# One core, a two-part transformer block: fillers, norm banks, token-wise last tiles, router, last expert and narrow value tiles

**Trace summary.** How to read it: one execution, slowest core, us unless ns; L and a number is a source line. 1 busy time by engine, 2 the same in 40 slices (tenths; PEclk the granted TensorE clock), 3 DMA queues, 4 the chain that set the end, 5 groups by cost and what they waited for, 6 DMA issues and landing times.

```text
span 1967.1 us, 33208 instructions
## 1 busy us (share of the span) xinstructions
PE 1893.8 (96%) x12988; PEld 1649.6 (84%) x12988; DVE 1175.3 (60%) x1615; ACT 1134.3 (58%) x1544; POOL 779.3 (40%) x348
## 2 busy tenths in 40 slices
PE   7999989999999999999999999999989999999997
PEld 7999878888887899989777888888878778888885
DVE  2222474766454122254123888988964688898897
ACT  4443556444454544343364777777764567777775
POOL 6888676530058788868673000000047400000000
PEclk9999999999999999999999999999999999999999
DMA  6545434210024555445447799999734479998992
GB/s 246 177 189 189 146 135 150 108 66 3 3 108 171 189 191 190 178 145 193 150 155 287 305 345 345 353 341 349 292 130 170 165 301 340 356 353 342 347 353 101
DMA packets 59314, 425.70 MB, mean 216 GB/s; under 512 B 6576, under 2 KB 7088, under 8 KB 8112
## 3 DMA queue, kind: packets, MB, share of 16 engines
q1 hardware_dynamic: 58032, 419.02, 56.9%
q10 hardware_dynamic: 1152, 4.85, 0.7%
HBM read 422.79 MB, written 1.05 MB: 215 GB/s over the span
## 4 chain that ended last, share of the span: by engine, by line
PE 90%; DVE 5%; ACT 3%; issue 1%; POOL 1%; DMA 0%; SPq 0%; ACTq 0%; DVEq 0%; POOLq 0%
PE ps L738 22%; PE ps L764 19%; PE ps L1322 11%; PE ps L1281 7%; PE ps L1283 7%; PE ps L1282 7%; PE ps L1017 7%; PE ps L1269 2%; PE ps L1304 1%; PE ps L784 1%; POOL w_low L695 1%; PE ps L926 1%; ACT w_high L1516 1%; ACT arena L1540 0%; PE ps L839 0%
## 5 line engine op out<-in xcount | busy, mean ns | idle before, releaser
L695 POOL TENSOR_TENSOR w_low<-ring,w_high 128x1024 fp32r<-128x1024 f32 x312 | 768.6, 2474 | 665.6 <-ACT w_high L1516 664.6
L1516 ACT ACTIVATE w_high<-ring 128x1024 fp32r<-128x1024 f32 x480 | 504.1, 1060 | 461.2 <-PE ps L764 203.8
L2493 DVE TENSOR_TENSOR w_low<-arena,w_high 128x1024 fp32r<-128x1024 f32 x312 | 373.3, 1222 | 35.4 <-ACT w_high L1516 32.1
L738 PE MATMUL ps<-x_high,w_high 128*128 128x256 f32 x1272 | 365.7, 287 | 6.5 <-DVE x_low L2019 6.5
L738 PE MATMUL ps<-x_low,w_high 128*128 128x256 f32 x1272 | 359.8, 283 | 0.0
L738 PE MATMUL ps<-x_high,w_low 128*128 128x256 f32 x1272 | 359.7, 283 | 0.0
L1516 ACT ACTIVATE w_high<-arena 128x1024 fp32r<-128x1024 f32 x312 | 323.6, 1060 | 58.9 <-PE ps L1283 42.0
L1281 PE MATMUL ps<-w_high,x_high 128*128 128x512 f32 x640 | 253.4, 396 | 3.3 <-DVE x_low L2575 2.8
L738 PEld LDWEIGHTS ps<-x_high,w_high 128*128 128x128 f32 x1272 | 243.7, 192 | 10.7 <-issue 7.9
L1283 PE MATMUL ps<-w_high,x_low 128*128 128x512 f32 x640 | 249.5, 390 | 0.0
L1282 PE MATMUL ps<-w_low,x_high 128*128 128x512 f32 x640 | 248.9, 389 | 0.0
(11 more groups left out here) (322 smaller groups left out, 2373.9 us busy)
## 6 DMA issues: line engine op xcount, KB each, us to landing
ring<-in_stream SPq DMA_DIRECT2D x240, 1024.0 KB, 4.8
arena<-in_stream SPq DMA_DIRECT2D x156, 1024.0 KB, 5.9
arena<-in_gains ACTq DMA_DIRECT2D x4, 512.0 KB, 4.0
con<-in_consts ACTq DMA_DIRECT2D x1, 1280.0 KB, 7.3
con<-in_consts SPq DMA_DIRECT2D x1, 1248.0 KB, 13.7
x<-in_x SPq DMA_DIRECT2D x2, 512.0 KB, 4.2
arena<-in_gate_bias ACTq DMA_DIRECT2D x1, 1024.0 KB, 4.6
out_dram<-arena SPq DMA_DIRECT2D x2, 512.0 KB, 2.7
```

What stands on the lines that cost most here:

```text
L695: nc.gpsimd.tensor_tensor(w_low[:, t % AHEAD, :], slot(SLOT[t // 2])[:, t % 2 * TW:t % 2 * TW + TW], w_high[:, t % AHEAD, :].bitcast(F32), ...
L738: mm = pe.matmul(dst, wp[rows, t % AHEAD, w], xp[rows, x0 + k, :], start=(k == 0 and n == 0), stop=(k == k_tiles - 1 and n == 2))
L1516: nc.scalar.activation(w_high[:, t % AHEAD, :], slot(SLOT[c])[:, t % 2 * TW:t % 2 * TW + TW], ACT.Copy)\
L2493: nc.vector.tensor_tensor(w_low[:, t % AHEAD, :], slot(SLOT[c])[:, t % 2 * TW:t % 2 * TW + TW], w_high[:, t % AHEAD, :].bitcast(F32), ALU. ...
```

**Timings so far.**

| | value |
|---|---|
| device time, median of 3 | 1970.94 us |
| profiled execution: its time / its span | 1968.87 us / 1967.1 us |
| granted TensorE clock, mean of the span | 0.993 |
| PE busy | 1893.8 us (96%) |
| chain that ended last, PE's share | 90% (DVE 5%, ACT 3%, issue 1%, POOL 1%) |
| POOL, w_low of a 128x1024 tile | 312 times, mean 2474 ns |
| ACT, w_high of a 128x1024 tile (from the ring) | 480 times, mean 1060 ns |
| DVE, w_low of a 128x1024 tile (from the arena) | 312 times, mean 1222 ns |
| fillers (`busy`, L784) | 116 matmuls of 128x256 f32, median 378 ns |

**Task.**

```
x += 0.5 * swiglu(norm(x))             # ffn1
x += mixer(norm(x))                    # mix: dilated attention (its values: dil_v) + rwkv, gated merge @ w_o
x += 0.5 * swiglu(norm(x));  x = norm(x)               # ffn2
x += retention(norm(x))                # ret
x += moe(norm(x))                      # moe0: router, 16 experts (1024 -> 512 -> 1024), 2 of one group per token
x += moba_attention(norm(x))           # moba
x += moe(norm(x));  return norm(x)     # moe1, final

def hier_moe(t):
    g = top1(softmax(t @ w_rg + b_rg));  e = top2((t @ w_re)[g] + b_re);  w = softmax(e)
    y += (silu(t @ w_gate[e]) * (t @ w_up[e]) * w * g_prob) @ w_down[e]
```

**Modification.** It does nine things. In ffn1 the eight fillers on a loaded table become twelve on a memset tile of ones, and wait for no load; the first weight tile has a transfer and a semaphore of its own, and the identity another. The transposes of a norm go to alternating banks, and `x_high`/`x_low` are waited for tile by tile, with the product that reads `x_low` third. The last two tiles (four in rwkv_out) of a row accumulation are run for token half 0 and then for token half 1. The merge of the mixer is done in quarters. The router's matmuls run over banks as they arrive, and the first expert starts when half of its gathered tokens are there. The last expert's gate and up come ahead of the down of the one before it, its down runs by column halves, and so does the scatter. The value tiles of the dilated attention are split over 768 of 1024 columns. Two tile splits and two evacuations of the rwkv stage are moved in the instruction order.

```diff
-    return order + [(UNITS - 1, 4), (UNITS - 1, 5)]
+    return order + [(last, 0), (last, 1), (last, 2), (last, 3), (last - 1, 4), (last - 1, 5), (last, 4), (last, 5)]
...
+        def norm_part(name, k):
+            if name in ("moe0", "moe1"):
+                return norm_banks(name)[k // 2][:, k % 2 * T:k % 2 * T + T]
+            return norm_banks(name)[k % 4][:, k // 4 * T:k // 4 * T + T]
...
+        def columns(t):
+            return AQ if 2 * START["dil_v"] <= t < 2 * START["dil_v"] + 8 else TW
...
-            sp.dma_start(con[:, 0:KEPT], consts[:, 0:KEPT]).then_inc(tables_loaded, 16)
-            sp.dma_start(ring[:, 0, :], stream[0]).then_inc(landed[0], 16)
+            sp.dma_start(con[:, 0:KEPT], consts[:, 0:KEPT]).then_inc(ident_loaded, 16)
             sp.dma_start(par[:, :], params).then_inc(tables_loaded, 16)
+            sp.dma_start(ring[:, 0, 0:TW], stream[0][:, 0:TW]).then_inc(first_tile, 16)
+            sp.dma_start(ring[:, 0, TW:CH], stream[0][:, TW:CH]).then_inc(landed[0], 16)
...
-                    if arriving is not None and k % 2 == 0:
-                        pe.wait_ge(x_low_ready, arriving + k + 2)
+                    if arriving is not None:
+                        pe.wait_ge(x_high_ready, arriving + k + 1)
...
-                    for n, (wp, xp) in enumerate(((w_high, x_high), (w_high, x_low), (w_low, x_high))):
+                    for n, (wp, xp) in enumerate(((w_high, x_high), (w_low, x_high), (w_high, x_low))):
+                        if arriving is not None and n == 2:
+                            pe.wait_ge(x_low_ready, arriving + k + 1)
...
+                apart = 2 * n - by_token
+                for j, toks in [(j, (0, 1)) for j in range(apart)] + \
+                        [(j, (tok,)) for tok in range(NT) for j in range(apart, 2 * n)]:
...
-                busy({"ffn1": 8, "ret": 14, "moba": 2}.get(name, 5), wk[3])
+                if name != "ffn1":
+                    busy({"ret": 14, "moba": 2}.get(name, 5), wk[3])
+                order = range(KT) if name in ("moe0", "moe1") else (0, 4, 1, 5, 2, 6, 3, 7)
...
-                    for f in range(2):
-                        add_rows(2 * c + f, hid_high[:, q, f, :], hid_low[:, q, f, :], first and f == 0,
-                                 last and f == 1, ACC[name], D, turn)
+                    for toks in ((0,), (1,)) if last else ((0, 1),):
+                        for f in range(2):
+                            add_rows(2 * c + f, hid_high[:, q, f, :], hid_low[:, q, f, :], first and f == 0,
+                                     last and f == 1, ACC[name], D, turn, toks)
...
             def s_ffn1():
-                pe.wait_ge(tables_loaded, 32)
+                pe.wait_ge(ones_ready, 1)
+                for _ in range(12):
+                    pe.matmul(wk[3][:, 0:2 * P], ones[:, 0:P], ones, start=True, stop=True)
+                pe.wait_ge(ident_loaded, 16)
...
-                accumulate("rwkv_out", START["rwkv_out"], 4, pairs_ready=z_low)
-                for tok in range(NT):
-                    pe.wait_ge(merge_done, tok + 1)
-                    for k in range(KT):
+                accumulate("rwkv_out", START["rwkv_out"], 4, pairs_ready=z_low, by_token=4)
+                for quarter in range(4):
+                    tok = quarter // 2
+                    pe.wait_ge(merge_done, quarter + 1)
+                    for k in range(quarter % 2 * 4, quarter % 2 * 4 + 4):
...
-                pe.wait_ge(turned_by_act, 2 * l + 2)
-                pe.wait_ge(turned_by_dve, 2 * l + 2)
-                for tok in range(NT):
-                    for k in range(KT):
+                for k in range(KT):
+                    if k % 2 == 0:
+                        pe.wait_ge((turned_by_act, turned_by_dve)[k // 2 % 2], 2 * l + k // 4 + 1)
+                    for tok in range(NT):
...
-                        pe.wait_ge(picked_low, 2 * (BLOCKS * l + b) + 2)
+                        pe.wait_ge(picked_low, 2 * (BLOCKS * l + b) + (2 if u else 1))
...
+                def down_by_half(u):
+                    pe.wait_ge(expert_low, UNITS * l + u + 1)
+                    high, low = turned_hidden(x_high, u), turned_hidden(x_low, u)
+                    for half in range(2):
+                        cols = slice(half * 512, half * 512 + 512)
+                        for part in range(4):
...
-                turn(UNITS - 1)
-                down(UNITS - 1, range(4))
+                gate(LAST, [0, 1])
+                turn(LAST - 1)
+                gate(LAST, [2, 3])
+                pe.wait_ge(expert_low, UNITS * l + LAST)
+                up(LAST, range(4))
+                down(LAST - 1, [0, 1])
+                turn(LAST)
+                down(LAST - 1, [2, 3])
+                down_by_half(LAST)
                 scatter(BLOCKS - 1)
...
-                accumulate("moba_out", START["moba_out"], 4,
...
+                                    5: after_four, 6: after_five, 7: out_of(7)}, by_token=0)
...
                 norm("ffn1", None)
+                split_to(2)
+                act.wait_ge(tables_loaded, 16)
+                norm_gain("ffn1", [("ffn1_norm", 0)])
                 split_to(AHEAD)
-                act.wait_ge(tables_loaded, 32)
-                norm_gain("ffn1", [("ffn1_norm", 0)])
```

More of the change, by code:

```diff
@@ L104, in unit_order @@
     order = [(0, 0), (0, 1), (0, 2), (0, 3)]
-    for u in range(1, UNITS):
+    last = UNITS - 1
+    for u in range(1, last):
         order += [(u, 0), (u, 1), (u - 1, 4), (u - 1, 5), (u, 2), (u, 3)]
-    return order + [(UNITS - 1, 4), (UNITS - 1, 5)]
+    return order + [(last, 0), (last, 1), (last, 2), (last, 3), (last - 1, 4), (last - 1, 5), (last, 4), (last, 5)]
 ORDER = unit_order()
@@ L605, in two_blocks @@
         xT = pairs(8)
+        ones = A(7)[:, 0:2 * P]
         scratch = A(7)[:, 0:256]
@@ L702, in _ @@
             assert before_solve * 12 == 2 * START["gate_a"] + AHEAD
-            with pool.Fori(1, before_solve) as i:
+            narrow = 2 * START["dil_v"] // 12
+            assert narrow * 12 == 2 * START["dil_v"]
+            with pool.Fori(1, narrow) as i:
+                for t in range(12):
+                    low(t, i)
+            for t in range(narrow * 12, narrow * 12 + 12):
+                low(t)
+            with pool.Fori(narrow + 1, before_solve) as i:
                 for t in range(12):
@@ L751, in project2, with add_rows @@
                 project_pair(2 * c, bank, x0, turn, arriving)
-            def add_rows(t, high, low, first, last, use, width=D, turn=None):
+            def add_rows(t, high, low, first, last, use, width=D, turn=None, toks=range(NT)):
                 wait_tile(t, turn)
-                for tok in range(NT):
+                for tok in toks:
                     ts = slice(tok * P, tok * P + P)
@@ L767, in add_rows, with accumulate @@
                                 mm.then_inc(acc_done, 1)
[L768 to L776, removed]
+                if NT - 1 in toks:
+                    mm.then_inc(tiles_used, 1)
+            def accumulate(name, c, n, x0=0, width=D, pairs_ready=None, between=None, by_token=2):
+                apart = 2 * n - by_token
+                for j, toks in [(j, (0, 1)) for j in range(apart)] + \
+                        [(j, (tok,)) for tok in range(NT) for j in range(apart, 2 * n)]:
+                    if 0 in toks:
+                        if between and j in between:
+                            between[j]()
+                        if pairs_ready and j % 2 == 0:
+                            pe.wait_ge(pairs_ready, j // 2 + 1)
                     at = (x0 + j) % (2 * KT)
                     add_rows(2 * c + j, x_high[:, at, :], x_low[:, at, :], j == 0, j == 2 * n - 1,
-                             ACC[name], width)
+                             ACC[name], width, toks=toks)
             def busy(n, bank):
@@ L788, in norm @@
                 n = NORM[name]
-                busy({"ffn1": 8, "ret": 14, "moba": 2}.get(name, 5), wk[3])
-                banks = norm_banks(name)
+                if name != "ffn1":
+                    busy({"ret": 14, "moba": 2}.get(name, 5), wk[3])
+                order = range(KT) if name in ("moe0", "moe1") else (0, 4, 1, 5, 2, 6, 3, 7)
                 for tok in range(NT):
                     pe.wait_ge(norm_scaled, NT * n + tok + 1)
-                    for k in range(KT):
-                        at = k % 2 * T + tok * P
-                        mm = pe.transpose(banks[k // 2][:, at:at + P], xn[:, tok, k * P:k * P + P], ident)
+                    for k in order:
+                        mm = pe.transpose(norm_part(name, k)[:, tok * P:tok * P + P], xn[:, tok, k * P:k * P + P], ident)
                         if tok == 1:
@@ L1289, in gate @@
                         b = u // PER_GROUP
-                        pe.wait_ge(picked_low, 2 * (BLOCKS * l + b) + 2)
+                        pe.wait_ge(picked_low, 2 * (BLOCKS * l + b) + (2 if u else 1))
```

(67 more changed lines are left out.)

47 lines of the change are left out of this document (24 added, 23 removed).

**Forecast.** The prediction took TensorE to bound the kernel, busy 1893.8 of 1967.1 us. Its terms summed to 26 to 28 us, of which it took 22 off, part meeting the next wait: 1949 us, range 1939 to 1961.

**Effect.** The edit saved 0.66% of the run time.

| | before | after |
|---|---|---|
| device time, median of 4 | 1971.2 us (1970.91 to 1971.6) | 1957.95 us (1953.29 to 1960.39) |
| profiled execution: its time / its span | 1968.87 / 1967.1 us | 1953.29 / 1951.5 us |
| granted TensorE clock, mean of that span | 0.993 | 0.994 |

The ratio is 0.9934, with a 95% interval of 0.9914 to 0.9954. The profiled execution is the shortest of the four; the others have spans of 1955.7 to 1958.6 us at mean granted clocks of 0.990 to 0.993.

What follows compares the result with a forecast made beforehand.

Steps and rivals of the forecast that it cites:

- The start: Kernel start: PE's 7.21 us table wait and 5.21 us of fillers shrink as transposes start near the identity's arrival; 4 us.
- The last expert: End of both MoE stages: neighbour's down fills the gap, 2.2 + 1.6 us, column halves about 1 us; 10 us for two.
- The value tiles: Dilated attention: PE waits 5.2 us for POOL's remainders; three quarters of the columns cut POOL's 2474 ns to about 1.86 us; 4 us.
- The first products of a stage: First products of a stage: the 6.5 us wait for the first x_low tiles should lose some 4 us.
- the token order: Last tiles of row accumulations: nothing to 2 us, since the second token half still ends last with its chain unchanged.
- The strongest way to a slower time: Some eight stage boundaries: last tiles' buffers come back late, next splits start late at POOL's 2.5 us per tile; 1976 us.
- The merge: Merge of the mixer: its 3.6 us wait should lose some 2 us.
- Router and first expert: Head of the MoE stages: halves for the router and the first expert give perhaps 2 us.

**Why the prediction was right, and where it was not.**

**Outcome and main cause.** The forecast was 1949 us, 1939 to 1961; measured were 1957.95. Direction and range were right. The gain of 13 us (ratio 0.9934, 0.9914 to 0.9954) comes chiefly from three places. The granted clock differs between executions, so the parts are compared by span times mean granted clock, on which the change as a whole is worth 12.6 us. There the last expert of each MoE stage, whose gate and up now run ahead of its neighbour's down, is worth 8.7 us, the new start 5.4 us, and the narrow value tiles with the moved evacuations 3.3 us, each measured by putting that one part back. The token order of the last tiles gives 4.3 us of it back: without it the kernel takes 1951.87 us, ratio 0.9898 (0.9886 to 0.9911). These four add up to 13.1 us; what is left, about half a microsecond the other way, is within the scatter of this measure. With the slope that all these kernels share, an estimate of 1.35 us of span for each 0.001 of clock, the parts come to 8.2, 4.9, 4.3 and -4.8 us of 13.0; either way each is uncertain by some 2 us. By the medians alone the old start costs nothing (1957.86 us) and the old last expert 6 us (1963.9 us). That the time fell within the range is in part luck: the forecast gained 22 us, and what it missed both ways (terms worth nothing or a loss, and a part worth 2.3 us that it did not count) is within the 22 us of its width.

**The start (forecast 4 us): right, a little small.** The first product starts at 13.06 us, before at 18.25. With the old start put back alone the profiled span grew by 4.0 us, and span times clock by 5.4; the median did not move, with clocks of up to 0.996 where the changed kernel had at most 0.994.

**The last expert (forecast 10 us for two stages): right.** Behind the last downs of moe0 and moe1 TensorE is 5.1 and 5.4 us earlier by the traces; put back alone, the old order cost 8.7 us of span times clock. The forecast counted 2.2 us of gap and 1.6 us of a slower down per stage. The second comes and goes: with the old order put back the last down of moe1 ran at a granted clock of 1.00, in 5.79 us, and the stage was still 4.0 us longer; that of moe0 ran where the clock was 0.57, in 8.62 us, and cost 6.0. So the gap is the gain in both, and the clock adds to it where it falls.

**The value tiles (forecast 4 us): right mechanism, size wrong.** POOL's splits became as short as estimated (about 1.85 us for 768 columns), but the wait for the first tiles remains: TensorE's waits for POOL there went from 5.0 to 3.5 us, and to 5.5 with the wide tiles put back alone, so the term is 1.5 to 2 us. The forecast took the whole wait for a matter of POOL's pace by columns. But 2.5 us of what is left stand ahead of the third value tile, whose `w_high` ACT had finished at 266.75 us, and POOL's split of that one tile took 6.0 us. It began together with a scan on DVE (in the changed kernel; start us, us, instruction):

```profile
266.83 6.00 POOL L714 TENSOR_TENSOR w_low<-ring,w_high 128x768 fp32r<-128x768 f32 x1 [1.21 <-ACT w_high L1583]
```

```profile
266.82 4.42 DVE L2253 TENSOR_TENSOR_SCAN arena<-arena 128x2048 f32<-128x2048 f32 x1
```

The split ends 1.6 us behind the scan. In the kernel before, and with the wide tiles put back, the split that meets this scan takes 6.25 and 6.33 us, so fewer columns shorten it by little. That the scan is the cause is read from the traces; no run moved it.

**Two moved evacuations: missed.** The forecast has no term for them. Before they were moved, TensorE waited 2.3 us for `x_low` at the last heads of the dilated attention; the wait is gone after the change, and came back, at 2.3 us, when the order was put back.

**The first products of a stage (forecast 4 us) and the token order (forecast 0 to 2 us): the step that failed.** Alternating banks, the waits tile by tile and the new order of the three products did what they were counted for, together: from the start of the last transpose of a norm to the first product it is 0.27 us where it was 1.55, at the mixer, ffn2 and the retention. But the forecast held the token order at "nothing to 2" and looked only at the chain of add, square and scale of the second token half. It overlooked what the order does to ACT: a tile's buffer comes free only in the second token pass, so ACT's last split ends as the accumulation ends, and the table load of 1.28 us for the square root, hidden before, falls onto the path. From ffn1's last product to the mixer's first, and likewise at the norm of ffn2, the times are 6.38 us before, 6.17 with the change, and 5.11 with the change less its token order. The strongest way to a slower time that the forecast gave, late buffers, was thus the right mechanism, but at the table load and not at POOL's splits, and at 4.3 us instead of more than the whole gain.

**The merge (forecast 2 us): not seen as such.** TensorE's wait for it was 3.6 us and is 3.7. The first transposes behind the merge no longer wait, but the later quarters wait 1.6 and 2.1 us in their place. From the last product ahead of the merge to the last one of the accumulation behind it takes 29.56 us in the kernel before and 29.50 us in a kernel that differs from the changed one only by two splits of DVE's in the MoE stages, whose merge is that of the changed kernel and whose granted clock over this stretch is the same, 0.94. In the trace of the changed kernel it takes 30.04 us, with the clock at 0.89. So quarters moved the wait and did not shorten it. No run had this part alone.

**Router and first expert (forecast 2 us): wrong sign.** Their new order put a split of 1.22 us and four small operations into DVE's chain behind the second gathered half, where DVE had been free ahead of the first. From the last product ahead of moe1 to the first expert's turn (the transposes of its hidden rows) it takes 36.00 us, before 35.05, and 34.99 with DVE's order put back. My first account of it, that two splits should stand ahead of the router's logits, fell: moved there alone they left the head at 30.90 us from the router's first product, no shorter than 30.14.

**What stays open.** The time of the same kernel varies by up to 10 us with the granted clock: the kernel with the old start took 1957.2 us at 0.995 to 0.996 and 1967 at 0.989. That spread is no smaller without the new start (10 us) and is there in the kernel before (1965.6 to 1973.75). Without the token order five runs lie within 2.8 us, which are too few to say that the spread is gone there. So the clock, not the order of the work alone, decides some microseconds of each run; which boundary loses it in which run is not settled here, nor whether a part of the change makes a high clock likelier: with the old start put back four of seven executions reach 0.995, and of 34 with the new start three.

**What to carry to other kernels.**

Before you change the order in which a buffer is used, follow who waits for that buffer, and what that engine does next: here a reorder on TensorE delayed ACT's last split, and an activation table load slid from a hidden place onto the path. When an in-order engine has an idle stretch ahead of a result that it waits for, put the work that waits for nothing there, and nothing between that result and the chain that follows. Where one split of many takes three times as long as its neighbours, look at what the other engines do in that time before you count on its size. Where the clock differs between executions by more than the effect, compare span times granted clock and equal places of the two traces beside the medians, and say how far the three agree.

**What the runs showed of the hardware.**

The granted clock falls in different places in executions of nearly the same program. Over 399 to 410 us, far from any part that differs between them, the changed kernel's trace and that of the kernel without the token order show (us, length, then busy time of PE, PEld, DVE, ACT and POOL, PEclk, DMA share, GB/s):

```profile
399.00:410.00 11.00, 9.12 (x162) 7.56 (x158) 7.35 (x26) 4.37 (x18) 0.64 (x2) 1.00 0.23 92
```

```profile
399.00:410.00 11.00, 9.41 (x110) 7.11 (x110) 5.31 (x16) 2.48 (x8) 0.63 (x2) 0.53 0.22 89
```

One ran at the full level there, the other at about the lower one (1.2 of 2.4 GHz), with TensorE busy for nine of the eleven microseconds in both, and got through 110 products instead of 162. Within each kernel the span grows by 1.1 to 1.6 us for each 0.001 by which the mean granted clock is lower.

DVE and POOL held each other up. In the changed kernel POOL's split of 128x768, 1.82 to 1.86 us for most of its neighbours, took 6.0 us from 266.83 us on, together with DVE's scan of 4.42 us from 266.82 us on. Behind the scan, while POOL split tile after tile, two DVE operations of 128x8 took 1.70 and 1.77 us, where others of that shape take 0.17, and each ended within 0.03 us of the end of a split. The long split is there in the kernel before (6.25 us), with the token order taken out (6.00), with the old start (6.00) and with the wide tiles (6.33).

The Trainium skill, page "TensorE: Matmul & The Clock Gate", section "What's actually happening", says that the hardware's watch on activity runs free and is not reset when a kernel starts, so that the number of slow products at a kernel's start varies from run to run. The runs here vary, too: seven of one kernel gave mean clocks from 0.989 to 0.996. That the falls in mid-kernel, and the spread of the times with them, have this reason is not shown by any run.
